# Attention bias tiles of 67 partitions loaded as two transfers, of 64 partitions and of 3

**Profiler page.** How to read it: one execution, slowest core, us unless ns; L and a number is a source line. 1 busy time by engine, 2 the same in 40 slices (tenths; PEclk the granted TensorE clock), 3 DMA queues, 4 the chain that set the end, 5 groups by cost and what they waited for, 6 DMA issues and landing times.

```text
span 2005.4 us, 43905 instructions; the slowest of 8 cores (1980.4 to 2005.4 us)
## 1 busy us (share of the span) xinstructions
PE 1719.3 (86%) x16720; PEld 1136.0 (57%) x16720; DVE 1057.3 (53%) x1780; ACT 664.4 (33%) x1454; POOL 483.5 (24%) x441
## 2 busy tenths in 40 slices
PE   8976788799989999898988898999998688877966
PEld 5432333575433666666666666666645565556965
DVE  3399972405224466676766667675438133224642
ACT  2233325322533333333333334342221132212752
POOL 2265520330030323232323333231110000110100
PEclk9987778899998789999999999999999798887987
DMA  5211111224121010101010101000032332223532
GB/s 170 74 52 42 42 43 34 77 68 137 53 83 45 2 36 2 37 2 36 2 36 2 37 3 36 23 15 22 24 122 70 126 101 78 80 72 108 180 113 75
DMA packets 34368, 118.40 MB, mean 59 GB/s; under 512 B 4889, under 2 KB 8601, under 8 KB 33116
## 3 DMA queue, kind: packets, MB, share of 16 engines
q1 hardware_dynamic: 34164, 115.60, 18.2%
HBM read 111.49 MB, written 4.10 MB: 58 GB/s over the span
## 4 chain that ended last, share of the span: by engine, by line
PE 50%; DVE 15%; issue 13%; DMA 11%; ACT 8%; POOL 2%; DVEq 0%; ACTq 0%; SPq 0%; POOLq 0%
PE ps L466 17%; PE ps L795 15%; DMA na_bias<-in_bias 8%; PE ps L541 3%; PE ps L525 3%; DMA ring<-in_w_c 3%; DVE sg L1675 3%; PE ps L569 2%; PE ps L826 2%; POOL na_bm L1365 1%; DVE z_out L1563 1%; PE ps L513 1%; PE ps L558 1%; ACT L1197 1%; PE ps L774 1%
## 5 line engine op out<-in xcount | busy, mean ns | idle before, releaser
L466 PE MATMUL ps<-xn,ring 128*128 128x512 f32 x1168 | 598.2, 655 | 53.2 <-ACT z_in L993 43.0
L466 PEld LDWEIGHTS ps<-xn,ring 128*128 128x128 f32 x1168 | 227.4, 206 | 311.8 <-issue 304.6
L1426 POOL TENSOR_TENSOR lev<-ab,level 128x256 f32<-128x256 f32 x192 | 146.6, 764 | 419.2 <-DVE ab L1729 359.3
L466 PE MATMUL ps<-loc_n,ring 128*128 128x134 f32 x768 | 114.3, 309 | 46.8 <-DMA ring<-in_w_c 43.0
L466 PEld LDWEIGHTS ps<-loc_n,ring 128*128 128x128 f32 x768 | 106.6, 216 | 54.0 <-issue 53.4
L1744 DVE TENSOR_TENSOR inv_t<-inv_t,ps 128x256 f32<-128x256 f32 x160 | 64.6, 406 | 129.7 <-PE ps L795 128.0
L1230 ACT ACTIVATE prod<-ps 128x256 f32<-128x256 f32 x160 | 60.5, 384 | 210.0 <-PE ps L795 205.6
L795 PEld LDWEIGHTS ps<-inv,lev 64*64 64x64 f32 x2560 | 85.4, 137 | 68.5 <-issue 67.3
L795 PE MATMUL ps<-inv_t,prod 64*64 64x64 f32 x2560 | 98.8, 227 | 20.9 <-ACT prod L1230 19.9
L1563 DVE SCALAR_TENSOR_TENSOR z_out<-z_pad,apar,z_out 128x512 f32<-128x512 f32 (+1 forms) x136 | 114.0, 839 | 0.2 <-issue 0.2
L795 PEld LDWEIGHTS ps<-inv_t,prod 64*64 64x64 f32 x2560 | 88.1, 139 | 41.8 <-issue 40.7
(11 more groups left out here) (212 smaller groups left out, 3124.0 us busy)
## 6 DMA issues: line engine op xcount, KB each, us to landing
ring<-in_w_a SPq DMA_DIRECT2D x56, 512.0 KB, 3.6
ring<-in_w_b SPq DMA_DIRECT2D x37, 512.0 KB, 3.7
ring<-in_w_c SPq DMA_DIRECT2D x36, 512.0 KB, 18.2
ring<-in_w_out SPq DMA_DIRECT2D x16, 640.0 KB, 4.0
ring<-in_w_out SPq DMA_DIRECT2D x20, 512.0 KB, 3.6
ring<-in_w_mem SPq DMA_DIRECT2D x16, 512.0 KB, 3.6
na_bias<-in_bias SPq DMA_DIRECT2D x8, 536.0 KB
xT<-in_x SPq DMA_DIRECT2D x4, 512.0 KB, 10.1
```

Of the source, the lines that this page charges most:

```text
L466: ins = mm(ps[:, n % 2, 0:w], ring[:, n % RING, k * P:(k + 1) * P], src[:, k, 0:w], start=k == 0, stop=k == KD - 1)
L1426: g_.do(q_levels, nc.gpsimd.tensor_tensor(lev[:, d, v % 2, :, :], ab[:, d, :, 0:C], level[:, d, v, :].unsqueeze(1).to_broadcast([P, QUAD, ...
```

**Old kernel.**

- median time, lowest, highest: 2006.74 us, 2006.17, 2007.58
- the profiled execution: its own time, span of its slowest core: 2006.97 us, 2005.4 us
- busy share of the span: TensorE, VectorE, ScalarE, GpSimd: 86%, 53%, 33%, 24%
- chain that ended last, by engine: TensorE, VectorE, DMA: 50%, 15%, 11%
- of the chain, the load of the bias (`na_bias<-in_bias`): 8%
- weight tile of the second layer (`ring<-in_w_b`), 512 KB, from issue to landing: 3.7 us (median)
- weight tile of the third layer (`ring<-in_w_c`), 512 KB, from issue to landing: 18.2 us (median)

**Computes.**

```python
def mixer_natten(qkv, rpb):            # 16 heads of 64; rows of 64 tokens
    def row_block(r):                  # one row of queries, a window of 8 x 16 keys
        sc = jnp.einsum('bqhd,bikhd->bhqik', qr, kb)
        bias = jnp.take(rpb_cols, s - r + jnp.arange(kr) + WIN_R - 1, axis=1)
        sc = sc + jnp.transpose(bias, (0, 2, 1, 3))
        sc = jnp.where(col_mask, sc, NEG_INF)
        pr = jax.nn.softmax(sc, -1)
        return jnp.einsum('bhqik,bikhd->bqhd', pr, vb)

def trunk(...):
    for l in range(DEPTH):
        h = rms_norm(x, pre_norm[l]) @ w_in          # mixer columns | memory query | gate
        tok = mixer(h)                               # mixer_natten in layer 2
        mo = memory_attention(h, mem, mem_norm[l], w_mem_kv[l])
        br = concat([tok, mo]) * silu(gate)
        x = x + rms_norm(br @ w_out, post_norm[l])
```

**Change tried.** Each load of a bias tile, and that of the mask, is issued as two transfers, rows 0 to 63 and rows 64 to 66. Both count on the same semaphore, and GpSimd waits for both. The sums, the buffers and the order of the issues are as before.

```diff
+QT_ROWS = (slice(0, 64), slice(64, QT))
...
                     if i:
                         sp.wait_ge(bm_ready, i)
-                    sp.dma_start(na_bias[0:QT, :, :, :].rearrange("p t h k -> p (t h k)"), bias[i]).then_inc(bias_in, 16)
+                    for rows in QT_ROWS:
+                        sp.dma_start(na_bias[rows, :, :, :].rearrange("p t h k -> p (t h k)"), bias[i][rows]).then_inc(bias_in, 16)
                 if name == "pairs" and (i, s) == (0, 1) and kind == 2:
-                    sp.dma_start(na_mask[0:QT, :, :], na_window).then_inc(mask_in, 16)
+                    for rows in QT_ROWS:
+                        sp.dma_start(na_mask[rows, :, :], na_window[rows]).then_inc(mask_in, 16)
...
-                    pool.wait_ge(mask_in, 16)
+                    pool.wait_ge(mask_in, 32)
                     for i in range(8):
-                        pool.wait_ge(bias_in, i * 16 + 16)
+                        pool.wait_ge(bias_in, i * 32 + 32)
```

**Effect.** The edit saved 1.3% of the run time.

The changed kernel is 1.3% faster: the ratio to the kernel before is 0.9874 (95% interval 0.9826 to 0.9922), about 25 us. Its two undisturbed executions took 1986.0 and 1981.1 us; two others were disturbed and are left out. The forecast of 1956 us (1936 to 1974) had the direction, and twice the gain.

What follows compares the result with a forecast made beforehand. The prediction took the chain of waits to run through the bias loads, reaching TensorE as waits for weight tiles queued behind them. Terms 45.7 + 7 + 3 - 5 gave about 51 us gain: 1956 us, range 1936 to 1974 us.

Steps and rivals of the forecast that it cites:

- 67 rows run on one DMA engine of 16, 64 on all: Neighbourhood attention's bias and mask loads: 67 rows use few of 16 DMA engines, 64 all; 64 rows land in about 4 us.
- the waits for weight tiles, 45.7 us: TensorE waits 45.7 us for weight tiles queued behind a bias, seven times, once 16.4 us; nearly all should go.
- the 3 us expected from earlier value tiles: Neighbourhood attention layer: the first value tiles arrive sooner, a gain of about 3 us.
- The added issues: Nine more transfer issues on the sync engine, about 0.25 us each, off the path.
- 5 us for waiting more on VectorE: Closer-packed attention units make TensorE wait more for VectorE, before 10.0 us over five waits; 5 us taken off the gain.
- 7 us from a higher clock: TensorE, with fewer holes in its work, gets a higher clock, worth about 7 us over the six pairs.

**Why the prediction had the direction and twice the gain.**

**The main cause.** Loading 64 and 3 partitions instead of 67 took the bias loads and the weight tiles queued behind them off TensorE's path, 45.7 us of its waiting. About half of it was given back at once: the bias now lands early, and GpSimd's add of bias and mask (4.5 us, once for each of the eight head pairs) falls, six times in eight, on VectorE's multiply that normalizes the probabilities, which is held until the add ends. All six lie in the loop over the attention units, which got only 3.2 us shorter (212.5 to 209.3 us), although 26.6 us of the waiting lay in it. With that add moved behind the multiply and nothing else changed, the loop took 181.5 us, and the ratio to the kernel before fell from 0.9874 to 0.9770, from about 25 to about 46 us of gain; with the add left out, the gain was 51 us.

**Right: 67 rows run on one DMA engine of 16, 64 on all.** In the kernel before a bias took 24 to 26 us, and while nothing else was loading the DMA share was 0.07 (one sixteenth is 0.06); a load as 61 and 6 rows kept 0.06 and still took 22 to 24 us. With 64 and 3 rows the share was 0.86 from 1716.00 to 1718.90 us, while a bias and the end of the weight tile ahead of it loaded, and the weight tiles land in 4.0 us instead of 18.2. The Trainium skill, "DMA: Bandwidth & Descriptors", section "Why a DMA increments its semaphore by 16 and not by 1", says that a transfer runs on the largest number of engines up to 16 that divides the slowest dimension of both its sides; by that it is 1 for 67 and for 61 rows, and 16 for 64, and the traces agree with their 0.07, 0.06 and 0.86. On how many engines the 3 rows run, no run here shows alone.

**Right: the waits for weight tiles, 45.7 us.** All of them went. Of these 19.1 us lay ahead of the loop over the attention units (2.7 and 16.4); with the 3 us expected from earlier value tiles, 22 us were forecast there and 19.4 measured (108.5 to 89.1 us). The added issues were forecast at 0.25 us each and took about twice that (0.99 to 1.12 us for a pair), but the sync engine is not in the chain that ended last.

**Wrong: 5 us for waiting more on VectorE.** The forecast took off 5 us because closer-packed units would wait more for VectorE. This is the term that failed. It was sized by the waits of the kernel before, 10.0 us, as if VectorE's instructions kept their durations when GpSimd started at another time. They did not: the six multiplies grew from 1.22 to between 3.40 and 5.45 us. In the loop TensorE's waits for VectorE's chain rose from 12.2 us before (10.0 for the gated output and 2.2 for the multiply) to 33.1 us (28.7 and 4.4); with the add moved behind the multiply they were 14.6 us (12.4 and 2.2). So the term is about 21 us with the collision, and 2.4 us without it. GpSimd's wait for the slow load, read as idle and worth nothing, had set the start of its adds so that five of the six missed the multiplies; nothing in the kernel ensured that.

**Not there: 7 us from a higher clock.** The forecast expected TensorE to run faster with fewer holes in its work. But the holds put in new ones of up to 6.3 us: TensorE's busy time in the loop, 172.7 us before, was 175.3 us after on the profiled core, and 173.1 and 172.4 us in the mean of the eight cores. Behind a hole of 5.7 us the granted clock was 0.62 for 8 us, mostly the lower level of 1.2 GHz, and ten matmuls took 7.0 us; with the add moved, the hole at this place is 2.7 us long, the clock behind it 1.00, and the ten take 4.5 us. There the busy time of the loop was 166.0 us at a clock of 0.95: the 7 us of the forecast are there (6.7) once the add is moved. The two terms explain the loop: 33.1 - 14.6 = 18.5 us of waiting and 175.3 - 166.0 = 9.3 us of slower matmuls are the 27.8 us by which the loop of the changed kernel (209.3 us) is longer than with the add moved (181.5 us). Against the kernel before, 26.6 us of waiting for weight tiles went from the loop, 20.9 us came back as waiting for VectorE and 2.6 us as slower matmuls, which leaves the 3.2 us.

**What could have been read beforehand.** The trace of the kernel before held one such multiply of 5.06 us among its neighbours of 1.22, under the one add of GpSimd that fell on it. Both ended as a pair, the multiply 1.08 us after the add. The forecast did not ask where the adds would fall once the bias came early.

**What stays open.** Ahead of the loop GpSimd's first two adds now also fall on VectorE: one instruction of the norm took 5.00 us instead of 0.75, and one of the two picks of the window 10.8 instead of 6.8 us (one pick was held so before, too). Without the adds neither was held. From the first normalizing instruction to the loop it took, in the mean of the eight cores, 89.8 us with the change, 90.5 with the later adds moved and 87.2 without the adds, so these two holds may cost about 3 of the 5 us between 46 and 51 us of gain; a late start of these two alone was not tried.

**What to carry to other kernels.**

A tile of 67 partitions, loaded as one transfer on one DMA engine, cost more than its own load: the weight tiles queued behind it waited with it. Where the row count forces this, cut off the odd rows. When a load gets faster, ask whose start it moves, and lay that instruction against those of the engine that can hold it up or be held by it; a group's longest duration beside its median shows such collisions in the trace of before. An engine's idle wait may be what keeps it out of another one's way: where it must run in a busy stretch, let it wait for a gap, or cut its work into short instructions.

**What the runs showed of the hardware.**

VectorE's multiply with both inputs in SBUF does not slow down under a GpSimd add: it stands until the running GpSimd instruction ends, and ends 1.08 us later, at 1.22 us of its own. A reduction in the same shadow kept its 1.22 us. With the add in four pieces the hold shrank to at most 1.0 us (2.21 us in all). The Trainium skill, "SBUF — State Buffer", section "Who interferes with whom", states that a VectorE instruction with two SBUF inputs contends with a GpSimd instruction that reads SBUF, that this is an exclusive lock, and that a reduction never contends; the traces agree, with these numbers. GpSimd is held as well: its add took 5.34 us instead of 4.50 where it met the pick of the window, and, cut in four, one piece took 2.25 us instead of 1.25 where it met a multiply.

The price of a hold is not only its length: a third of the 27.8 us by which the loop was longer than with the add moved (9.3 us) was TensorE's slower matmuls, at a clock of 0.89 instead of 0.95.
